# Column sums of squares moved ahead of the stage boundary, and another order of the next stage's first operations

**Profile.** One profiled execution on the slowest core, in us unless ns is written; L12 is line 12 of the kernel. 1 busy time (PEld: TensorE's weight loads), 2 busy tenths in 40 slices (PEclk: granted clock), 3 DMA queues, 4 the chain that ended last, 5 costly groups with the idle time before them and its releaser, 6 DMA issues. The chain is left out here.

```text
span 3577.8 us, 74899 instructions
## 1 busy us (share of the span) xinstructions
PE 3420.2 (96%) x30362; PEld 3098.7 (87%) x30362; DVE 1535.6 (43%) x2710; ACT 1191.1 (33%) x2265; POOL 1199.1 (34%) x896
## 2 busy tenths in 40 slices
PE   8999999998999999999999999999989999999998
PEld 8999999776778899999999999987767777878886
DVE  5331244445766444332053313344557674453312
ACT  3222352112445334222232223521235443342222
POOL 4444335210002243444434443342100023534442
PEclk9999999998999999999999999999989999999999
DMA  3333222001112232333223332220021112323332
GB/s 96 91 89 89 73 66 59 3 3 47 46 34 60 57 92 67 94 91 89 80 81 91 90 90 64 72 51 3 3 54 42 42 48 70 96 71 94 94 93 72
DMA packets 464413, 236.60 MB, mean 66 GB/s; under 512 B 20862, under 2 KB 462476, under 8 KB 464156
## 3 DMA queue, kind: packets, MB, share of 16 engines
q1 hardware_dynamic: 464156, 232.92, 23.2%
HBM read 230.50 MB, written 2.10 MB: 65 GB/s over the span
## 5 line engine op out<-in xcount | busy, mean ns | idle before, releaser
L561 POOL TENSOR_TENSOR W_low<-W,W_high 128x512 fp32r<-128x512 f32 (+1 forms) x544 | 720.9, 1326 | 878.1 <-ACT W_high L634 877.4
L156 PE MATMUL PS<-u_high,W_high 128*128 128x264 f32 (+1 forms) x2944 | 902.9, 307 | 11.7 <-DVE u_low L424 8.3
L157 PE MATMUL PS<-u_low,W_high 128*128 128x264 f32 (+1 forms) x2944 | 893.3, 303 | 0.0
L158 PE MATMUL PS<-u_high,W_low 128*128 128x264 f32 (+1 forms) x2944 | 893.1, 303 | 0.0
L634 ACT ACTIVATE W_high<-W 128x512 fp32r<-128x512 f32 (+1 forms) x544 | 335.6, 619 | 992.1 <-PE PS L158 953.8
L156 PEld LDWEIGHTS PS<-u_high,W_high 128*128 128x128 f32 x2944 | 556.0, 189 | 41.3 <-DVE u_low L424 10.7
L157 PEld LDWEIGHTS PS<-u_low,W_high 128*128 128x128 f32 x2944 | 556.2, 189 | 24.1
L158 PEld LDWEIGHTS PS<-u_high,W_low 128*128 128x128 f32 x2944 | 553.9, 188 | 22.8
L156 PE MATMUL PS<-u_high,dW_high 128*128 128x264 f32 (+1 forms) x1408 | 425.8, 302 | 9.8 <-ACT pj_ml L1670 3.2
L158 PE MATMUL PS<-u_high,dW_low 128*128 128x264 f32 (+1 forms) x1408 | 403.7, 287 | 0.0
L157 PE MATMUL PS<-u_low,dW_high 128*128 128x264 f32 (+1 forms) x1408 | 403.4, 286 | 0.0
(11 more groups left out here) (368 smaller groups left out, 5484.0 us busy)
## 6 DMA issues: line engine op xcount, KB each, us to landing
W<-in_ffn_w_in SPq DMA_DIRECT2D x352, 256.0 KB, 2.9
dW<-in_w_in SPq DMA_DIRECT2D x172, 256.0 KB, 2.9
W<-in_ffn_w_out SPq DMA_DIRECT2D x160, 256.0 KB, 2.8
W<-in_w_in SPq DMA_DIRECT2D x80, 256.0 KB, 3.0
W<-in_w_branch SPq DMA_DIRECT2D x48, 256.0 KB, 2.9
W<-in_w_out SPq DMA_DIRECT2D x32, 256.0 KB, 2.9
W<-in_ffn_w_out SPq DMA_DIRECT2D x32, 128.0 KB, 2.2
xt<-in_x SPq DMA_DIRECT2D x4, 512.0 KB, 4.6
```

The costliest lines, as they stand in the source:

```text
L156: nc.tensor.matmul(dst, wh, xh, start=first, stop=False)
L157: nc.tensor.matmul(dst, wh, xl, start=False, stop=False)
L158: return nc.tensor.matmul(dst, wl, xh, start=False, stop=final)
L561: g.tensor_tensor(WL[:, r, 0:nk], W[:, r, 0:nk], WH[:, r, 0:nk].bitcast(F32), ALU.subtract).then_inc(S("split"), 1)
```

**Timings so far.**

| | before |
|---|---|
| median of 3 runs | 3591.61 us (3588.63 to 3592.12) |
| the profiled execution | 3579.56 us, span 3577.8 us |
| mean granted TensorE clock | 0.978 |
| TensorE busy | 3420.2 us (96%) |
| VectorE, ScalarE, GpSimd busy | 1535.6, 1191.1, 1199.1 us |

**Reference program.**

```python
def _rms_norm(x, g):
    xf = x.astype(jnp.float32)
    y = xf * lax.rsqrt(jnp.mean(xf * xf, axis=-1, keepdims=True) + NORM_EPS)
    return (y * g.astype(jnp.float32)).astype(x.dtype)
...
    for l in range(DEPTH):
        g = norm_gain[l]
        h = h + 0.5 * _rms_norm(_swiglu(_rms_norm(h, g[0]), ffn_w_in[l, 0], ffn_w_out[l, 0]), g[1])
        u = _rms_norm(h, g[2])
        ...
        mixed = jnp.sum(gates * proj, axis=2) @ w_out[l]
        h = h + _rms_norm(mixed, g[3])
        h = h + 0.5 * _rms_norm(_swiglu(_rms_norm(h, g[4]), ffn_w_in[l, 1], ffn_w_out[l, 1]), g[5])
```

**Change tried.** The sums of the seven tiles' squares are issued at the end of the stage that makes them, into bank 4, by matmuls with one column of ones instead of 64; the next stage adds only the eighth tile's. The filler at the stage's end goes from seven matmuls to five. The column sums of the RWKV stage also use one column. In the FFN stages the first W_high stands ahead of the root, the second to fourth straight behind it, and VectorE makes u_low of the tile before ahead of the next addition to h.

```diff
+        def token_square_sums(bank, src, first, last):
+
+            for j, (t0, n) in enumerate(ST_):
+                ins = nc.tensor.matmul(PS[0:n, bank, 64 * j:64 * j + 1], src[:, t0:t0 + n], ones[:, 0:1],
+                                       start=first and j == 0, stop=last, skip_group_check=True)
+            return ins
+
+        def early_sums(pe):
+
+            pe.wait_ge(S("out_put"), KD - 1)
+            pe.wait_ge(S("added"), KD - 2)
+            token_square_sums(POST_BANK, ssq[:, 2], True, False)
...
                     pe.wait_ge(S("h_out"), 4)
                     firstp.turn(pe, PS[:, 2])
+                    pe.wait_ge(dve_own, 2)
+                    pe.wait_ge(S("ones_set"), 1)
+                    pe.wait_ge(S("h_out"), 2 * len(QT))
+                    token_square_sums(POST_BANK, ssq[:, 2], True, False)
...
                 nc.scalar.activation(self.rq[:, 0], ones[:, 0:8], ACT.Sqrt).then_inc(S("table"), 1)
+                if between:
+                    between(act, -1)
                 self.root(act, 0)
...
             def tensor_post(self, pe):
-                self.column_sums(ssq[:, 2], True, False)
-                self.column_sums(ssq[:, 1], False, True).then_inc(S("summed"), 1)
+                token_square_sums(POST_BANK, ssq[:, 1], False, True).then_inc(S("summed"), 1)
...
                 for k in range(KD):
                     own(nc.vector.tensor_tensor(fo[:, k], fo[:, k], self.spread, ALU.mult))
-                    nc.vector.tensor_tensor(h[:, k], h[:, k], fo[:, k], ALU.add).then_inc(S("h_new"), 1)
                     if self.later and k:
                         low(k - 1)
+                    nc.vector.tensor_tensor(h[:, k], h[:, k], fo[:, k], ALU.add).then_inc(S("h_new"), 1)
...
                             nextp.turn(pe, PS[:, 0])
-                        else:
-                            pe.wait_ge(S("out_put"), KD - 3)
-                            lead.occupy(pe, 7)
+                        early_sums(pe)
+                        if not nextp:
+                            lead.occupy(pe, 5)
...
-                            for n in {None: (0, 1), 0: (2,), 1: (3,), 5: (4,), 6: (5,), 7: (6,)}.get(k, ()):
+                            for n in {-1: (0,), None: (1, 2, 3), 5: (4,), 6: (5,), 7: (6,)}.get(k, ()):
                                 high(n, n // R, n % R, 4)
...
-                    pe.wait_ge(S("out_put"), KD - 3)
-                    for _ in range(7):
+                    early_sums(pe)
+                    for _ in range(5):
                         nc.tensor.matmul(PS[:, 0, 0:P], ones[:], ones[:], start=True, stop=True)
```

More of the change, by code:

```diff
@@ L52 @@
 EARLY = 4
+POST_BANK = 4
 QT = [(0, N_META)] + [(N_META + P * j, P) for j in range(SEQ // P)]
@@ L256, in _ @@
                     g.sem_inc(S("ident"), 1)
-                    g.memset(ones[:], 1.0)
+                    g.memset(ones[:], 1.0).then_inc(S("ones_set"), 1)
                     own(g.memset(half_ones[:], 0.0))
@@ L325, in __init__ @@
                 self.idle = PS[:, banks[2], 0:P]
-                self.sums = PS[:, banks[0]]
+                self.bank = banks[0]
                 self.wide_sums = PS[:, banks[0]:banks[0] + 2, 0:H2]
@@ L362, in scalar @@
                             between(act, k)
[L364 to L369, removed]
             def spread_out(self, pe, x):
@@ L395, in tensor_square @@
                 if not self.later:
-                    self.column_sums(self.ring[k % 2], k == 0, k == KD - 1).then_inc(S("h_summed"), 1)
+                    token_square_sums(self.bank, self.ring[k % 2], k == 0, k == KD - 1).then_inc(S("h_summed"), 1)
                     self.occupy(pe, 1 if k < KD - 1 else 4)
@@ L408, in factor @@
                 rq = self.rq[:, x]
-                nc.vector.tensor_scalar(rq[:, 0:full], self.sums[:, 0:64 * full:64], 1.0 / D_MODEL, EPS, ALU.mult, ALU.add)
-                own(nc.vector.tensor_scalar(rq[0:m, full:full + 1], self.sums[0:m, 64 * full:64 * full + 1], 1.0 / D_MODEL,
+                sums = PS[:, self.bank if x else POST_BANK]
+                nc.vector.tensor_scalar(rq[:, 0:full], sums[:, 0:64 * full:64], 1.0 / D_MODEL, EPS, ALU.mult, ALU.add)
+                own(nc.vector.tensor_scalar(rq[0:m, full:full + 1], sums[0:m, 64 * full:64 * full + 1], 1.0 / D_MODEL,
                                             EPS, ALU.mult, ALU.add))
```

**After the run.** The kernel needs nearly the same time, 0.33% more.

| | before | after |
|---|---|---|
| median | 3587.12 us (3579.76 to 3594.83, 20 runs) | 3598.97 us (3593.85 to 3604.67, 20 runs) |
| the profiled execution | 3579.56 us | 3595.18 us |
| its span | 3577.8 us | 3593.5 us |
| its mean granted clock | 0.978 | 0.968 |
| TensorE busy | 3420.2 us | 3442.2 us |

The ratio is 1.0033, 95% interval 1.0026 to 1.0040: slower by 11.9 us.

What follows compares the result with a forecast made beforehand. TensorE was taken to bound the kernel, 3420 of 3578 us. Terms +0.2 - 1.0 + 0.2 - 0.5 + 1.5 summed to 0.4 us gained, no measurable difference: 3592 us predicted, in 3586.5 to 3597.5.

Steps and rivals of the forecast that it cites:

- TensorE ends 0.75 us later at the end of five stages: At five stage boundaries, early square sums and a shorter filler make TensorE end, and the next stage start, about 0.75 us later.
- The factor (the scale of the first norm) comes 0.95 us earlier in an FFN stage after a merge, and after the last one, where 0.2 us are left net: At an FFN stage's start the factor goes about 0.95 us earlier; after the last FFN stage that nets 0.2 us.
- The first W_high ahead of the root holds the root back: In FFN stages the root comes 2 us later at layer 2's first FFN (0.5 us lost), 0.4 us after a merge.
- The first FFN gains 1.5 us: Layer 1's first FFN, where the sums run long, gains 1.5 us.
- u_low ahead of the next h, and no W_high between tiles, win back TensorE's wait: In FFN stages this removes most of TensorE's 2.4 us wait for its first two u_low tiles.
- Each RWKV stage gets back 0.25 us for 0.75 us, 0.5 us lost: In the two RWKV stages rq's memset is late, so only about 0.25 us returns for 0.75: 0.5 lost in each.
- The way to a slower end: Idle before late roots drops the clock to 1.2 GHz; two to four boundaries cost 2 us more each, about 3599 us.

**Why the prediction was wrong.**

The forecast was 3592 us and no measurable difference; the kernel took 3598.97 us and became 0.33% slower, 11.9 us. (The forecast started from the 3591.61 us of three runs; over 20 runs the kernel before took 3587.12 us.) The main cause is the clock of TensorE at the start of the two RWKV stages. The change also cut the sums of the RWKV stage's own squares from 64 streamed columns to one. These sums are a loop of eight rounds, one for each tile of channels, of ten passes each. In the trace after the change the granted clock falls to 0.50 in the middle of the loop and stays there to its end, where it was 1.00 before, and the way from the stage's start to its first large product grows from 24.0 and 24.5 us to 30.2 and 30.1 us: 11.7 us of the 15.6 us between the two profiled executions. One column in this loop alone, put into the kernel before, made it 0.34% slower (interval 0.19 to 0.49%), as much as the whole change. The changed kernel with 64 columns put back there alone was 0.13% slower than before (0.03 to 0.23%).

Step by step:

- *TensorE ends 0.75 us later at the end of five stages.* Right. ScalarE's idle time at the barrier grew from 1.00 to 1.66 us after layer 2's merge and from 0.96 to 1.63 us before layer 1's RWKV stage.
- *The factor (the scale of the first norm) comes 0.95 us earlier in an FFN stage after a merge, and after the last one, where 0.2 us are left net.* Right in kind: from the start to the factor 1.68 us instead of 2.84 us, 1.16 us earlier. In the last post-norm the root came 1.02 us sooner, but the execution ended only 0.4 us sooner from there, so against the 0.67 us later start that is a loss of 0.2 to 0.3 us.
- *The first W_high ahead of the root holds the root back.* Right after a merge (0.35 us later, 0.4 forecast), oversized at layer 2's first FFN: 4.78 us from the stage's start instead of 3.70 us, 1.1 us later where 2 us were forecast.
- *The first FFN gains 1.5 us.* It gained 2.4 us from its start to the reading of its sums, and 1.7 us net of its own end.
- *u_low ahead of the next h, and no W_high between tiles, win back TensorE's wait.* Borne out by the order put alone into the kernel before, whose four FFN starts were 0.5 to 1.5 us shorter, with a total of 1.0004 (0.9993 to 1.0014). In the changed kernel the two FFN stages after a merge did not gain: they took 0.3 and 0.2 us more to the reading of their sums, with the clock at 1.2 GHz for 6.8 us at each start.
- *Each RWKV stage gets back 0.25 us for 0.75 us, 0.5 us lost.* This is the step that failed. The 0.25 us was right (the first root came 0.3 us earlier), but the sum ended there: it took the other half of the change in that stage, one column instead of 64 in the loop, as costing nothing. By duration at full clock it did cost nothing (ten passes took 1.22 us with 64 columns and 1.08 us with one). What it changed was the clock. The two stages lost 6.1 and 5.5 us up to the first large product, not 0.5 us each.
- *The way to a slower end was idle time ahead of late roots, with the clock at 1.2 GHz behind them, at two to four boundaries for 2 us each, about 3599 us.* It came in part. At the two FFN stages after a merge TensorE idled 1.4 and 1.5 us for the root, as it had not before, and from within that idle time on the clock was 1.2 GHz for 6.8 us. Idle time alone doesn't bring this: with 64 columns in all the sums TensorE idled 1.4 and 1.6 us there, the clock stayed full, and these stages took 29.00 and 28.70 us to the reading of their sums instead of 30.04 and 29.45 us. So this route cost 0.8 to 1.0 us at each of two boundaries. The main loss came by another one, a loop in which TensorE was busy for 5.00 of 5.00 us by its record. That 3599 us is close to the measured time is luck.

The loop was also a bad place for a fall. At full clock a round of sums and filler takes TensorE 1.35 us and VectorE needs 1.36 us for the tile, so TensorE had no room there, and at half clock, 2.36 us, it became the bound at once.

The Trainium skill's page "TensorE: Matmul & The Clock Gate" (section "What's actually happening") says that the gate is set by how busy the PE has been recently, with two levels. The trace agrees on the levels: every record of the clock shows 0.50 or 1.00, and values between are means of a stretch. The trace doesn't bear out "busy" if it is read as the busy share of the profile, which was full at both levels. The advice in the Trainium skill, on the same page, to avoid idle gaps (section "HAM oscillation — how this bites in real kernels") would not have warned here: TensorE's record has hardly a gap in the loop.

What stays open is, first, why a one-column loop loses the clock. That it hangs on how much is streamed is not shown. With a filler of 384 columns instead of 128 beside each one-column sum both loops fell, and with five fillers of 128 columns the clock was full in layer 1's loop and at 1.2 GHz in all of layer 2's, with the same instructions. Second, the 0.13% (64 columns put back in the loop) or 0.17% (in all sums) that remain. With 64 columns in all sums ScalarE's idle time ahead of the last six stages grew by 4.3 us in sum, and the four FFN stages together reached the reading of their sums 4.3 us sooner. The profiled span was 3578.6 us against 3577.8 us, and no clock was lost at the RWKV starts. But its runs spread over 22 us. That more of its executions lose the clock somewhere is likely by their mean clocks (0.971 to 0.978, before 0.974 to 0.979 on the same chip), but was not traced.

**What to carry to other kernels.**

Going from 64 streamed columns to one in these small float32 matmuls saved nearly nothing (ten passes took 1.08 us instead of 1.22 us) and cost 0.34% of the kernel by the clock. The busy share of TensorE gave no sign of it. So before and after making small matmuls thinner, read the granted clock of the stretch around them, in more than one place and more than one profile, since the same instructions kept the clock in one loop and lost it in the next. Here it showed in norms and reductions, where small matmuls stand alone for microseconds between the large products. Filler matmuls did not mend it: with five for one the kernel was 0.97% slower than before, with one of three times the width 0.52%.

When a small edit reaches a helper that is used elsewhere too, price every place that calls it: here the boundary was reckoned well and the loop that shared the helper was not looked at.

**What the runs showed of the hardware.**

- A full busy share of TensorE in the profile doesn't mean a clock of 2.4 GHz: with one-column passes it was busy for 5.00 of 5.00 us at a granted 0.50.
- One column instead of 64 in the loop of an RWKV stage: the clock fell to 1.2 GHz in seven loops of eight with one column, and in one of eight with 64.
- One column instead of 64 in the sums at the stage boundary: the clock was 1.2 GHz for 6.8 us at the start of an FFN stage after a merge in eight starts of eight with one column, and in none of eight with 64. Idle time of 1.4 and 1.6 us ahead of the root did not bring it down where all sums had 64 columns.
- With 64 columns a pass the clock can fall too: the loop of before lost it in one profile of the kernel with only the FFN order changed, where a stretch of 4 us showed 0.58 and the next 13 us 0.50. That start took 27.1 us instead of 20.5 us to the root of the new h's squares, 6.6 us more with the same instructions in that stage; the kernel before itself ran between 3578 and 3593 us on one chip.
- Once down in such a loop, the clock stayed down to its end in all eight fallen ones: for 28 us in layer 2 of the kernel with five fillers a round, though TensorE was never idle by its record.
